# Inverse of the recurrence with odd heads' X in the other partition half, first blocks by predicated copies, cache copies issued in the first projection

**Profiler page.** One profiled execution on the slowest core, in us unless ns is written; L12 is line 12 of the kernel. 1 busy time (PEld: TensorE's weight loads), 2 busy tenths in 40 slices (PEclk: granted clock), 3 DMA queues, 4 the chain that ended last, 5 costly groups with the idle time before them and its releaser, 6 DMA issues. The chain is left out here.

```text
span 2371.5 us, 49478 instructions; the slowest of 8 cores (2342.8 to 2371.5 us)
## 1 busy us (share of the span) xinstructions
PE 1884.4 (79%) x22061; PEld 1594.2 (67%) x22061; DVE 825.7 (35%) x1463; ACT 411.9 (17%) x873; POOL 886.1 (37%) x487
## 2 busy tenths in 40 slices
PE   4999999999993657878788888088968999963354
PEld 4999999999992546777777777034436777752221
DVE  3200000000001627878887876144441000041224
ACT  2100000000000212333333333011211000031210
POOL 3111111113314515656565653366632557400102
PEclk9999999999996768998989899598878999976777
DMA  7411122112214491121212110654513333248422
GB/s 195 131 65 51 66 68 68 64 63 82 81 44 105 104 162 40 41 65 41 65 40 65 40 41 12 179 189 151 158 30 123 112 111 108 76 121 178 148 87 73
DMA packets 112795, 215.98 MB, mean 91 GB/s; under 512 B 14508, under 2 KB 64356, under 8 KB 112408
## 3 DMA queue, kind: packets, MB, share of 16 engines
q1 hardware_dynamic: 102448, 171.26, 26.6%
q0 software_dynamic: 10112, 41.53, 5.3%
q10 hardware_dynamic: 24, 0.02, 0.0%
HBM read 161.94 MB, written 69.26 MB: 97 GB/s over the span
## 5 line engine op out<-in xcount | busy, mean ns | idle before, releaser
L196 PE MATMUL ei_ps<-ei_w_high,x_high 128*128 128x336 f32 (+4 forms) x1616 | 493.3, 305 | 30.0 <-DVEq L240 23.1
L196 PE MATMUL ei_ps<-ei_w_high,x_low 128*128 128x336 f32 (+4 forms) x1616 | 493.8, 306 | 0.0
L196 PE MATMUL ei_ps<-ei_w_low,x_high 128*128 128x336 f32 (+4 forms) x1616 | 493.4, 305 | 0.0
L196 PEld LDWEIGHTS ei_ps<-ei_w_high,x_high 128*128 128x128 f32 (+2 forms) x1616 | 296.4, 183 | 32.4 <-DVEq L240 23.1
L196 PEld LDWEIGHTS ei_ps<-ei_w_low,x_high 128*128 128x128 f32 (+2 forms) x1616 | 296.7, 184 | 1.8
L196 PEld LDWEIGHTS ei_ps<-ei_w_high,x_low 128*128 128x128 f32 (+2 forms) x1616 | 295.8, 183 | 1.8
L225 DVE COPY ei_stage<-ei_ps 128x336 f32<-128x336 f32 (+4 forms) x101 | 48.3, 479 | 587.3 <-PE ei_ps L196 587.3
L161 POOL TENSOR_TENSOR ei_w_high<-ei_w,ei_one 128x2688 fp32r<-128x2688 f32 (+1 forms) x13 | 54.2, 4166 | 505.9 <-PE ei_ps L196 497.4
L1164 PE MATMUL eo_b<-eo_w,eo_yT 128*128 128x512 f32 (+1 forms) x352 | 178.1, 671 | 8.7 <-ACT eo_yT L1279 8.7
L196 PE MATMUL oi_ps<-oi_w_high,x_high 128*128 128x512 f32 (+1 forms) x352 | 142.7, 405 | 6.1 <-POOL oi_w_low L164 6.1
L225 ACT COPY ei_stage<-ei_ps 128x336 f32<-128x336 f32 (+4 forms) x101 | 42.1, 416 | 599.3 <-PE ei_ps L196 599.3
(11 more groups left out here) (269 smaller groups left out, 3254.0 us busy)
## 6 DMA issues: line engine op xcount, KB each, us to landing
oi_w<-in_odd_w_in POOLq DMA_DIRECT2D x10, 2048.0 KB, 9.9
s_p<-ei_stage SPq DMA_DIRECT2D x120, 168.0 KB
eo_taps<-s_p SPq DMA_DIRECT2D x30, 512.0 KB, 8.9
em_cur<-s_p SPq DMA_DIRECT2D x32, 384.0 KB, 5.4
em_prv<-s_p SPq DMA_DIRECT2D x32, 384.0 KB, 7.2
ei_w<-in_w_rec POOLq DMA_DIRECT2D x8, 1344.0 KB, 8.5
s_p<-oi_stage SPq DMA_DIRECT2D x42, 256.0 KB, 2.0
out_kv_sample<-in_cache SPq DMA_DIRECT2D x1, 8160.0 KB
```

Source lines behind the costliest of these rows:

```text
L196: mm = nc.tensor.matmul(ps[n % NB][0:rows, 0:cw], x[:, k, lo:lo + rows], y[:, b, k, 0:cw], start=(k == 0 and i == 0), stop=(k == KD - 1 an ...
```

**Old kernel.**

| what | us |
| --- | --- |
| median of 3 runs | 2366.89 |
| lowest, highest run | 2365.78, 2381.3 |
| the profiled execution, span of its slowest core (core 2) | 2371.5 |
| fastest core of the profiled execution | 2342.8 |
| TensorE busy over the span | 1884.4 (79%) |
| VectorE busy over the span | 825.7 (35%) |

**Task.**

```python
def step(S, inp):                       # one token, all heads
    r_t, w_t, k_t, v_t, kk_t, a_t = inp
    sa = jnp.einsum('bhij,bhj->bhi', S, -kk_t)
    S = (S * w_t[:, :, None, :] + sa[..., None] * (kk_t * a_t)[:, :, None, :]
         + v_t[..., None] * k_t[:, :, None, :])
    return S, jnp.einsum('bhij,bhj->bhi', S, r_t)
...
p = x @ w_in                            # first projection of the even layer
...
kcat = jnp.concatenate([kv_buf[:, :, 0].astype(k.dtype), k], axis=1)
vcat = jnp.concatenate([kv_buf[:, :, 1].astype(v.dtype), v], axis=1)
new_buf = jnp.stack([kcat, vcat], axis=2)[:, Wb + T - keep:]
```

**Modification.** The units are grouped by head parity instead of by chunk. For odd units (group 1) X is kept in the partition half opposite to T, so the products of a level that interleave the two groups use all four 64x64 quarters of TensorE; each group's product for the new X still uses two. The first X is written by two `copy_predicated` into `X0`, a tile that holds the identity off the kept places, and the triangular part by two more into `AM`; both tiles get their identity once, on GpSimd. The four masks of the other kinds follow in the same step instead of in the next. U moves from its own PSUM bank into the banks of the right-hand side. The orders on the engines change. The cache copies are issued from ScalarE's queue after the first chunk of the first projection.

```diff
+                if also is not None and n == ends[0] + 1 - (ends[0] + 1 + parity) % 2:
+                    also(eng)
...
-            copy_out(act, nc.scalar.copy, 1, s["odd_out"], high_part, high_w)
+            copy_out(act, nc.scalar.copy, 1, s["odd_out"], high_part, high_w, beside)
...
-    cols = [tri, before, upto, before, upto, first, *off, eye, ends]
+    cols = [tri, before, upto, before, upto, first, *off, eye, ends, first & before]
...
-        group = [slice(HP * g, HP * g + HP) for g in range(2)]
+        group = [slice(g, UNITS, 2) for g in range(2)]
...
+        a_bank = lambda c, h: 2 + 2 * h + c
+        a_pair = lambda h: psum[:, 2 + 2 * h:4 + 2 * h, :]
...
-                if t == 1:
-                    beside(sp)
...
+            g.tensor_copy(X0[:], each(c_eye, UNITS)).then_inc(s["eye"], 1)
+            for b in range(SLOTS):
+                g.tensor_copy(AM[:, b, :, ZB, :], each(c_eye, UNITS)).then_inc(s["eye"], 1)
...
-            def mask_zb(t, g):
-
-                dve.wait_ge(s["a_mm"], 2 * t + g + 1)
-                src = psum[:, 2 + 2 * g:4 + 2 * g, :].rearrange("p h (l k i) -> p l h k i", l=2, k=4)[:, :, :, ZB, :]
-                v.tensor_tensor(AM[:, t % SLOTS, group[g], ZB, :].rearrange("p (l h) i -> p l h i", h=2), src,
-                                c_kinds[:, ZB].unsqueeze(1).unsqueeze(1).broadcast_to([P, 2, 2, CHUNK]), ALU.mult).then_inc(s["zb_in"], 1)
-
-            def masks(t, g):
-
+            def first_blocks(t):
+
+                dve.wait_ge(s["a_mm"], 2 * t + 2)
+                if t:
+                    dve.wait_ge(s["tx_mm"], tx_count(t - 1, 1, 1))
                 for h in range(2):
-                    src = bank[2 + 2 * g + h].rearrange("p (l k i) -> p l k i", l=2, k=4)
-                    v.tensor_tensor(AM[:, t % SLOTS, HP * g + h:HP * g + HP:2, RB:, :], src[:, :, RB:, :],
+                    src = a_pair(h).rearrange("p c (l k i) -> p c l k i", l=2, k=4)[:, :, :, ZB, :]
+                    keep = c_first_in.unsqueeze(1).unsqueeze(1).broadcast_to([P, 2, 2, CHUNK])
+                    v.copy_predicated(X0[:, group[h], :].rearrange("p (c l) i -> p c l i", c=2), keep, src).then_inc(s["x0_in"], 1)
+
+            def mask_zb(t):
+
+                for h in range(2):
+                    src = a_pair(h).rearrange("p c (l k i) -> p c l k i", l=2, k=4)[:, :, :, ZB, :]
+                    keep = c_before.unsqueeze(1).unsqueeze(1).broadcast_to([P, 2, 2, CHUNK])
+                    v.copy_predicated(AM[:, t % SLOTS, group[h], ZB, :].rearrange("p (c l) i -> p c l i", c=2), keep, src).then_inc(s["zb_in"], 1)
+
+            def masks(t):
+
+                for c, h in ((0, 0), (1, 0), (0, 1), (1, 1)):
+                    src = bank[a_bank(c, h)].rearrange("p (l k i) -> p l k i", l=2, k=4)
+                    v.tensor_tensor(AM[:, t % SLOTS, HP * c + h:HP * c + HP:2, RB:, :], src[:, :, RB:, :],
                                     c_kinds[:, RB:, :].unsqueeze(1).broadcast_to([P, 2, 3, CHUNK]), ALU.mult).then_inc(s["masked"], 1)
...
-            def blocks_of_two(t, g):
-
-                a = AM[:, t % SLOTS, group[g], ZB, :]
-                dve.wait_ge(s["zb_in"], 2 * t + g + 1)
-                v.tensor_tensor(a, a, each(c_eye, HP), ALU.add).then_inc(s["eye_in"], 1)
-                dve.wait_ge(s["eye_in"], 2 * t + g + 1)
-                if t:
-                    dve.wait_ge(s["tx_mm"], tx_count(t - 1, L, g))
-                v.tensor_tensor(TX[:, g, 1, :, :], a, each(c_first, HP), ALU.mult).then_inc(s["x1"], 1)
-
             def level(t, lv):
+                dve.wait_ge(s["y_mm"], level_count(t, lv))
                 for g in range(2):
-                    dve.wait_ge(s["y_mm"], level_count(t, lv, g))
                     v.tensor_tensor(Ym[:, group[g], :], bank[g][:, 0:GW].rearrange("p (q n) -> p q n", q=HP),
...
-                run([(masks, t, 0), (level, t, 1), (masks, t, 1), (norm_a, t - 2), (prep_cprev, t + 1), (level, t, 2),
-                     (prep_kn, t + 1), (state, t - 1, 0), (prep_kp, t + 1), (level, t, 3), (prep_b, t + 1), (norm_b, t - 2),
-                     (prep_w, t + 2), (prep_z, t + 1), (level, t, 4), (prep_a, t + 2), (prep_kk, t + 2), (state, t - 1, 1),
-                     (level, t, 5), (norm_c, t - 2), (turned, t + 1, 0), (turned, t + 1, 1), (prep_ld, t + 2), (prep_bonus, t + 1),
-                     (mask_zb, t + 1, 0), (blocks_of_two, t + 1, 0), (mask_zb, t + 1, 1), (blocks_of_two, t + 1, 1),
-                     (prep_ss, t + 2)])
+                run([(level, t, 1), (norm_a, t - 2), (prep_cprev, t + 1), (level, t, 2),
+                     (prep_kn, t + 1), (state, t - 1, 0), (prep_kp, t + 1), (level, t, 3), (prep_b, t + 1),
+                     (norm_b, t - 2), (prep_w, t + 2), (prep_z, t + 1), (level, t, 4), (prep_a, t + 2), (prep_kk, t + 2),
+                     (state, t - 1, 1), (level, t, 5), (norm_c, t - 2), (turned, t + 1, 0), (prep_ld, t + 2), (turned, t + 1, 1),
+                     (prep_bonus, t + 1), (first_blocks, t + 1), (mask_zb, t + 1), (masks, t + 1), (prep_ss, t + 2)])
...
                     if lv == 0:
-                        m = a.copy(flat(TX[:, g, 0, :, :]), bank[g][:, 0:GW])
+
+                        dst, src = ((TX[:, :, 0], bank[0].rearrange("p (g n) -> p g n", g=2)), (TX[:, 1, 1], bank[1][:, 0:GW]))[g]
+                        m = a.copy(dst.rearrange("p g u n -> p g (u n)") if g == 0 else flat(dst), src)
                     elif lv < L:
-                        m = a.copy(TX[:, g].rearrange("p x u n -> p (x u n)"), bank[g])
+                        src = psum[:, 1:X_BANK + 1, 0:GW] if g else bank[0].rearrange("p (x n) -> p x n", x=2)
+                        m = a.copy(TX[:, g].rearrange("p x u n -> p x (u n)"), src)
                     else:
-                        m = a.copy(flat(X[:, t % SLOTS, group[g], :]), bank[g][:, GW:])
+                        src = bank[X_BANK][:, 0:GW] if g else bank[0][:, GW:]
+                        m = a.copy(X[:, t % SLOTS, group[g], :], src.rearrange("p (u n) -> p u n", u=HP))
...
+            def each_unit(g):
+
+                for k in range(HP):
+                    for e in range(2):
+                        yield k, 2 * k + g, e_rows[e], e_rows[e ^ g], slice(HD * k, HD * (k + 1))
+
+            def both_groups():
+
+                for here, there in zip(each_unit(0), each_unit(1)):
+                    yield 0, here
+                    yield 1, there
+
+            new_x = lambda g, x_, k: bank[X_BANK if g else 0][x_, (0 if g else GW) + HD * k:(0 if g else GW) + HD * (k + 1)]
+
+            def blocks_of_two(t):
+
+                pe.wait_ge(s["x0_in"], 2 * t + 2)
                 if t:
-                    pe.wait_ge(s["tx_new"], tx_count(t - 1, L, g))
-                for q, e, r_, col in each_head():
-                    m = mm(bank[g][r_, col], TX[r_, g, 1, q, :], c_eye[r_, :], start=True, stop=True)
+                    pe.wait_ge(s["tx_new"], tx_count(t - 1, L, 1))
+                for g in range(2):
+                    for k, u, r_, x_, col in each_unit(g):
+                        m = mm(bank[0][r_, GW * g + HD * k:GW * g + HD * (k + 1)], X0[r_, u, :], c_eye[r_, :], start=True, stop=True)
                 m.then_inc(s["tx_mm"], 1)
+                for k, u, r_, x_, col in each_unit(1):
+                    m = mm(bank[1][x_, col], c_eye[r_, :], X0[r_, u, :], start=True, stop=True)
+                m.then_inc(s["tx_mm"], 1)
 
             def level_y(t, lv):
+                pe.wait_ge(s["tx_new"], tx_count(t, lv - 1, 1))
+                if lv == 1:
+                    pe.wait_ge(s["zb_in"], 2 * t + 2)
+                for g, (k, u, r_, x_, col) in both_groups():
+                    m = mm(bank[g][x_, col], AM[r_, t % SLOTS, u, ZB, :], TX[r_, g, 0, k, :], start=True, stop=True)
+                m.then_inc(s["y_mm"], 1)
+
+            def level_tx(t, lv):
+
+                old_x = lambda g, k, u, x_: X0[x_, u, :] if lv == 1 and g == 0 else TX[x_, g, 1, k, :]
+                pe.wait_ge(s["ym"], 2 * level_count(t, lv))
+                if lv == 1:
+                    pe.wait_ge(s["masked"], 4 * t + 1)
+                if lv < L:
+                    for g, (k, u, r_, x_, col) in both_groups():
+                        mm(bank[g][r_, col], old_x(g, k, u, x_), Ym[x_, u, :], start=True, stop=True)
                 for g in range(2):
-                    pe.wait_ge(s["tx_new"], tx_count(t, lv - 1, g))
-                    for q, e, r_, col in each_head():
-                        m = mm(bank[g][r_, col], AM[r_, t % SLOTS, HP * g + q, ZB, :], TX[r_, g, 0, q, :], start=True, stop=True)
-                    m.then_inc(s["y_mm"], 1)
-
-            def level_tx(t, lv):
-                for g in range(2):
-                    pe.wait_ge(s["ym"], level_count(t, lv, g))
-                    if lv < L:
-                        for q, e, r_, col in each_head():
```

(91 more changed lines are left out.)

13 lines of the change are left out of this document (5 added, 8 removed).

**Forecast.** TensorE was taken to pace the recurrence's 17 steps of about 40 us; 30 us from the cache copies plus 17 x 5 made 115 us, cut to 95 for later masks and changed order: 2272 us, range 2228 to 2325.

**Effect.** Run time went up by 0.85%.

The changed kernel took 2391.8 us (median of 6 runs); the kernel before, in the same comparison, 2371.29 us. The ratio is 1.0085 with a 95% interval of 1.0046 to 1.0125: slower by 0.85%, about 20 us, where 95 us less was forecast. In some executions the cores of one die run at a lower granted clock and the time is some per cent longer; every ratio and interval here leaves these out.

What follows compares the result with a forecast made beforehand.

Steps and rivals of the forecast that it cites:

- TensorE sets its pace: Recurrence, 17 steps of about 40 us: TensorE, busy 86 of 100 us in a fixed order, sets the pace.
- the quarters: Recurrence: 352 instructions a step go from two to four quarters, saving 5.3 us, counted as 3 us a step.
- Later masks and the changed order take some back: Recurrence: these reduce the summed gain of 115 us to the 95 us forecast.
- The cache copies: Moved from a 78 us recurrence step, 38 us too long, into the projection, charged 8 us there: gain 30 us.
- First blocks: Recurrence: TensorE's wait of 3.5 us a step falls to about 1.5 with two predicated copies; gain 2 us a step.
- The case named for a slower kernel: Three-engine level chain adds 4 us a step, copies stall the projection: about 2400 us; slower by over 1% given 0.04.

Runs made afterwards that it cites:

- three pieces of the order put back: Changed kernel with decay scaling, norm square and second low-rank product back in their old places, against the kernel before: ratio 0.9881, mean step 38.65 us.

**Why the prediction was wrong.**

The forecast was 2272 us, 95 us less; measured were 20 us more. The main cause of the loss is one ScalarE instruction whose place was not weighed. The change moved the square for the norm behind the copy of the second chunk's right-hand side. VectorE, which works in a fixed order, stands for it in every step, up to 3.4 us in the stretch looked at, ahead of the mask of level 4. With that square alone put back the mean step fell from 42.3 to 38.6 us and the kernel took 0.9906 of the time before (0.9854 to 0.9958), instead of 1.0085. With that square alone moved late in the old recurrence (cache copies moved in both) the step grew from 40.1 to 43.1 us.

The square does not explain the whole miss. Of the 115 us between forecast and result it accounts for about 42 (0.0179 of the time). About 17 are the move of the cache copies, worth 13 us instead of 30. Most of the rest is the recurrence without the late square: it gained 15 us over the kernel with the copies moved alone (606 us from first to last products against 621.5), where 85 were counted and up to 20 taken back.

Point by point:

- **"TensorE sets its pace", so fewer nanoseconds per product count.** This is the step that failed first. The price was nearly right (16 ns an instruction on four quarters and 29 on two, where 14 and 31 were taken). The step did not follow it: with the square put back TensorE was busy for 28.8 us a step, where the old recurrence with the copies moved needs 33.0 us, but the step was only 1.6 us shorter (38.6 against 40.1 us). The forecast had 5 us a step, 3 for the quarters and 2 for the first blocks. With three pieces of the order put back, interleaving the groups gave 38.65 us a step and issuing them one after the other 38.59 us, ratios 0.9881 and 0.9887, though TensorE was busy 15 us less in 580. An engine that is 86% busy in a stretch still waits in it for a chain over three engines, and most of what it saved here became waiting. What four quarters bring alone, against two, stays open: no run changed only that.
- **"Later masks and the changed order take some back", 20 us in all.** Mis-sized: with the square alone put back the stretch from first to last products took 606 us and not 653, 47 us in all. The late square made VectorE's whole step late. With the square back the waits for the copy of kT went from 36.2 to 1.1 us, so the second new wait, the scaling of the decay ahead of that copy, mostly followed from the first. Putting the scaling back alone took 2.3 us off a step, and the two do not add up: all three displaced pieces back gave 38.65 us a step, no less than the square alone.
- **The cache copies: 38 us won in the recurrence, 8 us lost in the projection.** The first number was right: with the copies moved alone the stretch from first to last products was 38.5 us shorter. The second was 28.7 us. I had asked only whether TensorE would get its instructions; what stopped were the projection's stores. In the changed kernel a copy out of PSUM waited 44.8 us for an earlier store from its stage buffer, and TensorE worked 17.9 of 40 us. Alone the move is worth 0.9946, about 13 us and not 30.
- **First blocks, 2 us a step.** The wait fell as forecast: TensorE's wait for them went from 48.0 us in the stretch from 860 to 1440 us to 12.4 us, 2 to 3 us a step. Whether the step became shorter by it is not shown: no run changed this part alone, and all parts of the recurrence together, without the late square, gave 1.6 us a step.
- **The case named for a slower kernel, about 2400 us:** the levels' chain over three engines becomes the pace because the groups no longer overlap, 4 us a step, while the copies stall the projection. The number is close to the 2391.8 us, in part by luck. The stall of the projection came in the most part. The steps grew by 2.4 us, but the late square did that; with three pieces of the order put back, coupled and separate groups took the same time. Beside the late square the coupling was not free: taking the groups apart there gave 2.2 us a step.

What holds the steps at 38.6 us with the square back was not tried; the trace puts up to 7.4 us at a time on VectorE's wait for GpSimd's power function.

**What to carry to other kernels.**

When a change reorders several engines' lists, look up for each moved instruction who consumes it and where that consumer stands in its own fixed order: a 0.63 us instruction on an engine that is busy for 17% of the span cost 3.7 us a step here. Do not count nanoseconds saved on the busiest engine as time saved before the waits of the same stretch show that nothing else closes the step: here 4.2 us less work on it shortened the step by 1.6 us. A large memory-to-memory copy moved off one phase lands on the transfers of another; ask of the new place which stores free the buffers there: here the copies gave back 38.5 us in one phase and took 28.7 us in the other. And look in the trace whether an edit that takes a feature out takes all of it out: issuing the groups one after the other left half of their overlap on TensorE.

**What the runs showed of the hardware.**

- A VectorE instruction that reads and writes SBUF can be held until a GpSimd instruction ends. The scaling (L638) takes 0.42 us alone; on core 2 of the changed kernel it started at 1263.35 us and took 3.47 us, to 1266.82:

```profile
1263.35 3.47 DVE L638 TENSOR_SCALAR em_wa<-em_wa 128x512 f32<-128x512 f32 x1
```

```profile
1263.11 3.43 POOL L547 TENSOR_TENSOR em_prv<-em_prv,em_cur 128x1536 f32<-128x1536 f32 x1
```

  GpSimd's instruction ended at 1266.54 us. One step earlier the scaling started at 1222.63 us, ahead of the same GpSimd instruction at 1222.90, and took 0.59 us; GpSimd's then took 3.63 us and not 3.43. The Trainium skill, page "SBUF — State Buffer", section "Who interferes with whom", says that the two share a port pair which whoever comes first holds for its whole instruction; both steps agree. The median of the scaling on that core was 0.42 us before and 3.04 us after. With the square alone put back, and the scaling still ahead of the copy of kT, its median was 0.42 us again, so whether it is slow depends on when VectorE comes to it.
- The predicated copy out of PSUM, 128x256, took 438 ns, against 421 ns for the masking multiplication of the same size before.
- Beside memory-to-memory copies on another queue, whose packets take 4.1 us each, a copy into a stage buffer waited up to 44.8 us on VectorE for an earlier store of 168 KB, and a load of 1344 KB landed after 65.2 us; such a load took about 10 us in the kernel before.
- Products issued one group after the other overlap on TensorE when they use different 64x64 quarters: 32 instructions were started within 0.76 us, against 0.48 us interleaved and 0.93 us when both groups use the same quarters.
